# Two heads per step in an attention stage, with probabilities turned by a diagonal matrix and values transposed

### What does this kernel compute?

```python
def neighbourhood_attention(q, k, v, kc, vc, rpb):
    ...
        s_loc = jnp.einsum('bjhd,brjchd->bhjrc', q_r, k_win).astype(jnp.float32) * scale + bias
        s_ctx = jnp.einsum('bjhd,bnhd->bhjn', q_r, kc).astype(jnp.float32) * scale
        logits = jnp.concatenate([s_loc.reshape(B_, H, GRID_W, n_loc), s_ctx], axis=-1)
        p = jax.nn.softmax(logits, axis=-1).astype(v.dtype)
        p_loc = p[..., :n_loc].reshape(B_, H, GRID_W, kr, NA_COLS)
        p_ctx = p[..., n_loc:]
        return (jnp.einsum('bhjrc,brjchd->bjhd', p_loc, v_win)
                + jnp.einsum('bhjn,bnhd->bjhd', p_ctx, vc))
...
            y_lat = neighbourhood_attention(q, k, v, kc, vc, rpb[j]) @ w_out_na[j]
        h_lat = h_lat + m_lat[:, 2] * y_lat
```

### What does the change do?

Attention becomes 16 unrolled steps; a step is two neighbouring heads and one tile of 128 queries. The 1/8 scale and a minus sign are folded into the copy of the projected queries, so the running extreme is a minimum; bias is added over the 256 latent keys by one fused instruction per head that also gives their minimum, and the minimum over context keys is a separate reduction. The exponential reads PSUM directly, with scale -1. Each head's queries and keys are read in place, the two heads from rows 0 to 63 and 64 to 127, instead of from copies. The turn is a product with a diagonal matrix that holds the reciprocal sums. The weighing has the values stationary and the turned probabilities moving, so the output comes out transposed, the two heads in PSUM partitions 0 to 63 and 64 to 127; the final transposes go. The weights of the output projection are loaded and split before attention. The bias loads of all pairs now come after those weights are split, and both bias buffers lie in what was their landing buffer. The removed lines of the three engines' attention code are the functions shown above and are cut here.

```diff
-        bias = (hidden[:, :, :, :].rearrange("p a t f -> p (a t) f"),
-                sl0[:, 0:1024].rearrange("p (i n) -> p i n", i=4))
-        prob = sl0[:, 2048:3072].rearrange("p (b n) -> p b n", b=2)
-        probT = sl0[:, 3072:4096].rearrange("p (b n) -> p b n", b=2)
-        o_nat = sl1[:, 0:2048].rearrange("p (a d) -> p a d", a=TT)
-        q_cur = sl1[:, 2048:2560].rearrange("p (b n) -> p b n", b=2)
-        k_cur = sl1[:, 2560:3584].rearrange("p (b n) -> p b n", b=2)
+        bias = sl0[:, 0:2048].rearrange("p (b i n) -> p b i n", b=2, i=4)
+        prob = (hidden[:, :, :, :].rearrange("p a t f -> p (a t f)").rearrange("p (h n) -> p h n", h=2),
+                sl1[:, 0:1024].rearrange("p (h n) -> p h n", h=2))
+        probT = sl1[:, 1024:3072].rearrange("p (u h n) -> p u h n", u=2, h=2)
+        diag = sl1[:, 3072:3584].rearrange("p (u h n) -> p u h n", u=2, h=2)
+        nmax, total, rinv = st[:, 12:16], st[:, 16:20], st[:, 20:24]
...
+            for n in (10, 11):
+                load_cols(gu1(n), cols_of(w_na, 11 - n))
             zv = zed[:, WINC - 1:WINC - 1 + GRID * GRID].rearrange("r (j k) -> j r k", k=GRID)
-            def load_bias(b, i=None):
+            sp.wait_ge(z_land, 128)
+            sp.wait_ge(gu_lo, C + 2 * (GU_L1 + 11))
+            for i in range(HEADS // 2):
+                if i >= 2:
+                    sp.wait_ge(t_s, C + 2 * (i - 1))
                 for par in range(2):
                     for qt in range(TT):
                         for r2 in range(2):
-                            row = (2 * b + par) * NDR + WINR - 1 - (2 * qt + r2)
-                            rows4 = zv[:, row:row + 4, :] if i is None else zv[:, bass.ds(i * (4 * NDR) + row, 4), :]
-                            sp.dma_start(bias[b][64 * r2:64 * r2 + 64, 2 * par + qt, :]
-                                         .rearrange("p (r k) -> p r k", k=GRID), rows4).then_inc(bias_land[b], 16)
-            sp.wait_ge(res, C + 8)
-            sp.wait_ge(z_land, 128)
-            for b in range(2):
-                if b:
-                    sp.wait_ge(gu_lo, C + 2 * (GU_L1 + 10))
-                load_bias(b)
-            with sp.Fori(1, HEADS // 4) as i:
-                for b in range(2):
-                    sp.wait_ge(t_s, i * 8 + (C + 4 * b - 4))
-                    load_bias(b, i)
-            for n, spent in ((10, (t_pv, C + 2 * HEADS)), (11, (o_tr, C + 4))):
-                sp.wait_ge(*spent)
-                load_cols(gu1(n), cols_of(w_na, n - 10))
+                            row = (2 * i + par) * NDR + WINR - 1 - (2 * qt + r2)
+                            sp.dma_start(bias[64 * r2:64 * r2 + 64, i % 2, 2 * par + qt, 0:T]
+                                         .rearrange("p (r k) -> p r k", k=GRID), zv[:, row:row + 4, :]).then_inc(bias_land[i % 2], 16)
+            sp.wait_ge(t_pv, C + AT)
...
+                pool.tensor_tensor(v, wmask[:, None, None, :].to_broadcast([P, 4, 4, GRID]), v, ALU.subtract).then_inc(t_bias, 1)
...
+                           -HD ** -0.5 if u < 2 else 1.0)
                 hi(gu1(u + 6))
+            act.wait_ge(d_used, C + FF0)
+            hi(gu1(10), na_hi)
+            act.wait_ge(gu_used, C + gu1(8).n + 1)
+            hi(gu1(11), hi_gu[:, 0, :, :])
...
+            act.wait_ge(gu_lo, C + 2 * (GU_L1 + 12))
+            def exps(u):
+                for h in range(2):
+                    act.wait_ge(t_s, C + u + 1)
+                    if u >= 2:
+                        act.wait_ge(t_tr, C + 2 * (u - 1))
+                    n = 2 * (u % 2) + h
+                    act.activation(prob[u % 2][:, h, :], score_bank(u, h), ACT.Exp, bias=nmax[:, n:n + 1], scale=-1.0,
+                                   accum_out=total[:, n:n + 1]).then_inc(t_e, 1)
+            def turned(u):
+                act.wait_ge(t_tr, C + 2 * u + 1)
+                if u >= 2:
+                    act.wait_ge(t_pv, C + u - 1)
+                act.activation(probT[:, u % 2, 0, :], ptr, ACT.Copy).then_inc(t_ptA, 1)
+            def outs(i):
+                act.wait_ge(t_pv, C + 2 * i + 2)
+                act.activation(a_hi[:, i, :], py[:, 2 + i % 2, 0:T], ACT.Copy).then_inc(o_hi, 1)
+            exps(0)
+            for u in range(AT):
+                if u + 1 < AT:
+                    exps(u + 1)
+                turned(u)
+                if u % 2 and u > 1:
+                    outs(u // 2 - 1)
+            outs(AT // 2 - 1)
...
+            lo(gu1(10), (na_hi, na_lo))
+            lo(gu1(11), (hi_gu[:, 0, :, :], lo_gu[:, 0, :, :]))
+            def scores(u):
+                if u % 2 == 0:
+                    dve.wait_ge(t_bias, C + u // 2 + 1)
+                dve.wait_ge(t_qk, C + u + 1)
+                banks, n, part = (pg[:, 0:2, :], py[:, 0:2, :])[u % 2], 2 * (u % 2), st[:, 4 * (u % 2):4 * (u % 2) + 4]
+                dve.tensor_reduce(part[:, 2:4], banks[:, :, T:2 * T], AXX, ALU.min)
+                for h in range(2):
+                    dve.tensor_tensor_reduce(out=banks[:, h, 0:T], in0=banks[:, h, 0:T], in1=bias[:, u // 2 % 2, 2 * h + u % 2, :],
+                                             scale=1.0, scalar=3.0e38, op0=ALU.add, op1=ALU.min, accum_out=part[:, h:h + 1])
+                dve.drain()
+                dve.tensor_tensor(nmax[:, n:n + 2], part[:, 0:2], part[:, 2:4], ALU.min).then_inc(t_s, 1)
+            def weights(u):
+                n = 2 * (u % 2)
+                dve.wait_ge(t_e, C + 2 * u + 2)
+                dve.reciprocal(rinv[:, n:n + 2], total[:, n:n + 2])
+                dve.drain()
+                for h in range(2):
+                    ins = dve.tensor_scalar(diag[:, u % 2, h, :], ident[:, :], rinv[:, n + h:n + h + 1], None, ALU.mult)
+                ins.then_inc(t_dg, 1)
+            def turned(u):
+                dve.wait_ge(t_tr, C + 2 * u + 2)
+                if u >= 2:
+                    dve.wait_ge(t_pv, C + u - 1)
+                dve.tensor_copy(probT[:, u % 2, 1, :], pm).then_inc(t_ptB, 1)
+            def outs(i):
+                dve.wait_ge(o_hi, C + i + 1)
+                dve.tensor_tensor(a_lo[:, i, :], py[:, 2 + i % 2, 0:T], a_hi[:, i, :].bitcast(F32), ALU.subtract).then_inc(o_lo, 1)
+            scores(0)
+            scores(1)
+            for u in range(AT):
+                weights(u)
+                if u + 2 < AT:
+                    scores(u + 2)
+                turned(u)
+                if u % 2 and u > 1:
+                    outs(u // 2 - 1)
+            outs(AT // 2 - 1)
...
+            def score(u):
+                i, rows = u // 2, slice((u % 2) * P, (u % 2) * P + P)
+                if u >= 2:
+                    pe.wait_ge(t_e, C + 2 * (u - 1))
+                for half, keys in ((0, k_lat), (1, k_ctx)):
+                    for h in range(2):
+                        d = slice(HD * h, HD * h + HD)
+                        mm = pe.matmul(score_bank(u, h)[:, half * T:half * T + T], q_all[d, i, rows], keys[d, i, :],
+                                       start=True, stop=True)
+                mm.then_inc(t_qk, 1)
+            def turn(u):
+                pe.wait_ge(t_dg, C + u + 1)
+                for h in range(2):
+                    if u:
+                        pe.wait_ge(*((t_ptA, C + u), (t_ptB, C + u))[h])
+                    for kt in range(4):
+                        mm = pe.matmul((ptr, pm)[h][:, kt * P:kt * P + P], prob[u % 2][:, h, kt * P:kt * P + P], diag[:, u % 2, h, :],
+                                       start=True, stop=True)
+                    mm.then_inc(t_tr, 1)
+            def weigh(u):
+                i, cols_ = u // 2, slice((u % 2) * P, (u % 2) * P + P)
+                pe.wait_ge(t_ptA, C + u + 1)
+                pe.wait_ge(t_ptB, C + u + 1)
+                if i >= 2:
+                    pe.wait_ge(o_lo, C + i - 1)
+                    for h in range(2):
+                        d = slice(HD * h, HD * h + HD)
+                        mm = pe.matmul(py[d, 2 + i % 2, cols_], v_all[:, kt, (2 * i + h) * HD:(2 * i + h) * HD + HD],
+                                       probT[:, u % 2, h, kt * P:kt * P + P], start=kt == 0, stop=kt == 3)
+            score(0)
+            score(1)
+            for u in range(AT):
+                if u >= 2:
+                    weigh(u - 2)
+                if u + 2 < AT:
+                    score(u + 2)
+                turn(u)
+            weigh(AT - 2)
+            weigh(AT - 1)
+            project_rows(gu1(11), 0, cols_=lambda kt: (hi_gu[:, 0, kt, :], lo_gu[:, 0, kt, :]), halves=(o_lo, C + 1))
+            project_rows(gu1(10), 1, cols_=lambda kt: (na_hi[:, kt, :], na_lo[:, kt, :]), tile_done=True)
```

More of the change, by code:

```diff
@@ L218, in backbone @@
         a_mix_lo = lo_d[:, :, :, :].rearrange("p a b d -> p (a b d)").rearrange("p (k t) -> p k t", k=KD)
+        na_hi, na_lo = a_mix_hi, a_mix_lo
         yc_hi = hi_d[:, 1, :, :].rearrange("p b d -> p (b d)").rearrange("p (m t) -> p m t", m=4)
@@ L263, in backbone @@
         v_ev = sem("v_ev", "act")
```

(163 more changed lines are left out.)

### What did one profiled run look like?

The page is one execution under the profiler, slowest core; times in us unless marked ns, Lnnn a source line. Parts: engine busy times, 40 slices in busy tenths (PEclk is TensorE's granted clock), DMA queues, the critical chain, the costliest instruction groups (busy, mean ns, idle before and its releaser), DMA issues.

```text
span 2168.2 us, 28272 instructions
## 1 busy us (share of the span) xinstructions
PE 2056.1 (95%) x9578; PEld 1634.8 (75%) x9578; DVE 1480.5 (68%) x1503; ACT 1180.6 (54%) x1098; POOL 45.0 (2%) x43
## 2 busy tenths in 40 slices
PE   4999999999999999967999999999999999999996
PEld 2777777777888956656777878788787878878784
DVE  4355544444554344457889888898988889888885
ACT  3133343434334333334767767676776767677673
POOL 0000210000000101000000000000000000000000
PEclk8999999999999955578999999999999999999998
DMA  9641897868534301245999999999999999999992
GB/s 317 233 156 59 295 309 265 289 217 273 190 117 156 98 20 29 63 169 171 366 337 339 366 319 366 317 366 347 338 366 318 367 315 368 346 337 368 323 368 93
DMA packets 419992, 566.75 MB, mean 261 GB/s; under 512 B 33378, under 2 KB 337184, under 8 KB 419936
## 3 DMA queue, kind: packets, MB, share of 16 engines
q1 hardware_dynamic: 418720, 561.95, 76.7%
q0 software_dynamic: 1216, 4.02, 0.5%
HBM read 560.87 MB, written 5.04 MB: 261 GB/s over the span
## 4 chain that ended last, share of the span: by engine, by line
PE 87%; DVE 4%; issue 3%; DMA 2%; ACT 1%; DVEq 1%; SPq 1%; POOL 0%; ACTq 0%; POOLq 0%
PE pg L1368 16%; PE pg L1370 16%; PE pg L1369 16%; PE py L1368 8%; PE py L1370 8%; PE py L1369 8%; PE pg L1652 3%; PE py L1667 2%; PE turn_mix L1356 2%; PE py L1727 2%; PE py L1756 1%; PE turn_mix L1659 1%; PE turn_mix L1456 1%; DVE lo_gu L836 1%; PE turn_mix L1363 1%
## 5 line engine op out<-in xcount | busy, mean ns | idle before, releaser
L836 DVE TENSOR_TENSOR lo_gu<-raw_gu,hi_gu 128x2048 fp32r<-128x2048 f32 x332 | 759.5, 2292 | 294.7 <-ACT hi_gu L519 290.9
L519 ACT ACTIVATE hi_gu<-raw_gu 128x2048 fp32r<-128x2048 f32 x332 | 633.0, 1912 | 137.3 <-DMA raw_gu<-in_w_ff_up_dram 73.6
L1368 PE MATMUL pg<-hi_gu,a_hi 128*128 128x512 f32 x1368 | 553.0, 404 | 7.1 <-DVE a_lo L887 2.9
L1370 PE MATMUL pg<-lo_gu,a_hi 128*128 128x512 f32 x1368 | 536.4, 392 | 0.0
L1369 PE MATMUL pg<-hi_gu,a_lo 128*128 128x512 f32 x1368 | 535.3, 391 | 0.0
L845 DVE TENSOR_TENSOR lo_d<-raw_d,hi_d 128x2048 fp32r<-128x2048 f32 x148 | 339.7, 2295 | 27.2 <-ACT hi_d L532 25.7
L532 ACT ACTIVATE hi_d<-raw_d 128x2048 fp32r<-128x2048 f32 x148 | 283.1, 1913 | 70.2 <-PE py L1370 69.7
L1368 PEld LDWEIGHTS pg<-hi_gu,a_hi 128*128 128x128 f32 x1368 | 258.0, 189 | 71.7 <-issue 19.2
L1370 PEld LDWEIGHTS pg<-lo_gu,a_hi 128*128 128x128 f32 x1368 | 257.8, 188 | 55.9
L1369 PEld LDWEIGHTS pg<-hi_gu,a_lo 128*128 128x128 f32 x1368 | 258.6, 189 | 51.3 <-issue 1.9
L1368 PE MATMUL py<-hi_d,hT 128*128 128x512 f32 x680 | 269.9, 397 | 13.0 <-DVE hT L951 12.9
(11 more groups left out here) (219 smaller groups left out, 1945.9 us busy)
## 6 DMA issues: line engine op xcount, KB each, us to landing
raw_gu<-in_we_gate_dram SPq DMA_DIRECT2D x252, 512.0 KB, 7.7
raw_gu<-in_we_up_dram SPq DMA_DIRECT2D x252, 512.0 KB, 8.9
raw_d<-in_we_down_dram SPq DMA_DIRECT2D x126, 1024.0 KB, 6.9
raw_gu<-in_w_mod_dram SPq DMA_DIRECT2D x96, 512.0 KB, 5.8
raw_gu<-in_w_ff_gate_dram SPq DMA_DIRECT2D x44, 512.0 KB, 7.7
raw_gu<-in_w_ff_up_dram SPq DMA_DIRECT2D x44, 512.0 KB, 8.6
raw_d<-in_w_ff_down_dram SPq DMA_DIRECT2D x22, 1024.0 KB, 10.4
raw_gu<-in_w_qkv_dram SPq DMA_DIRECT2D x40, 512.0 KB, 4.7
```

Source lines behind the costliest of these rows:

```text
L519: act.activation(hi_gu[:, u.slot, 4 * h:4 * h + 4, :], raw_gu[:, u.raw_slot, 4 * h:4 * h + 4, :], ACT.Copy).then_inc(gu_hi, 1)
L836: dve.tensor_tensor(lo_gu[:, u.slot, k, :], raw_gu[:, u.raw_slot, k, :], hi_gu[:, u.slot, k, :].bitcast(F32), ALU.subtract).then_inc(gu_lo, 1)
L1368: pe.matmul(dst, a[0], b[0], start=first, stop=False)
L1370: return pe.matmul(dst, a[0], b[1], start=False, stop=last)
```

### How fast was the old version?

| | us |
|---|---|
| median of 3 runs | 2167.08 (2165.5 to 2169.37) |
| the profiled execution, its own time | 2169.96 |
| its span | 2168.2 |
| PE busy in the span | 2056.1 (95%) |
| DVE busy in the span | 1480.5 (68%) |
| ACT busy in the span | 1180.6 (54%) |
| first score product starts | 761.6 |
| first product of the output projection starts | 924.65 |

### What happened to the run time?

New time over old: 0.961, so faster.

The changed kernel takes 2083.35 us (2078.26 to 2084.11), the kernel before 2166.29 us on the same chip: ratio 0.961, 95% interval 0.9592 to 0.9629, so 83 us are gone. The profiled executions have spans of 2081.4 and 2168.2 us, 86.8 us apart, and mean granted clocks of 0.981 and 0.944.

A forecast was written before the change was run, and what follows sets the result against it. TensorE at its low clock was taken to bound attention. Steps of about 5.2 us, 83 us in all, plus some 12 us turn 163 us into about 95, 68 less: 2100 us predicted, range 2080 to 2137.

The forecast's parts named there:

- 2085 us if the clock stayed high throughout: Whole kernel: about 2085 us if TensorE's clock stays high throughout attention, against 2100 us predicted.
- A denser stream lifts the clock for most of the stage: Attention: denser TensorE work raises the clock for most of the stage, about 5.2 us a step on average, 83 in all.
- At the high clock TensorE needs 3.4 us a step and VectorE takes over: Attention step at the high clock: TensorE needs 3.4 us, so VectorE paces at 4 us a step.
- Bias loads, said to pace similarly: Attention at the high clock: bias loads pace similarly to VectorE's 4 us a step.
- The two heads overlap: Scores (row groups) and weighing (column groups): two heads run side by side; low-clock step 1.7 + 3.4 + 1.7 = 6.8 us.
- Filling, draining and the bias chain cost 12 us: Attention's ends: filling, draining and the earlier bias chain add some 12 us to the steps' 83 us.
- 163 us become 95: First score to output projection: 163 us becomes about 95, 68 us less; everything behind simply moves up.
- The final transposes and the weight load leave the path: End of attention: the final transposes and the weight load with its split leave the path; no separate size given.
- The way to slower: Attention: heads do not overlap, clock stays 0.50; 10.7 us a step, 171 against 149, kernel 2183 us; slower had chance 0.05.

### Why was the prediction right, and where its steps were off?

The prediction was 2100 us with a range of 2080 to 2137, and 2085 us if the clock stayed high throughout. The kernel took 2083.35 us, 83 us less than before. The mechanism, a clock that rises, was right; one step of the working, what TensorE needs at the high clock and which engine then paces, was not, and that 2085 lies so near is partly luck, as told below.

The main cause is TensorE's clock. Before, attention ran at the 1.2 GHz level (granted clock 0.50) from its first microseconds to its end while the profile called TensorE 100% busy; after, it ran at 2.4 GHz from 770 us on. Widening the narrow weighing products, which moved 64 columns against each load of 128 weight columns, was enough to bring the clock back in the old kernel: with these products alone widened to 128 columns, half of them unused, it went from 2167.0 to 2115.1 us, 51.9 of the 83 us, and its clock rose to 1.00. The changed kernel has this width too, but which of its parts lifts the clock there was not isolated: with its product turn made a transpose again, or its two heads' products issued one head after the other, the clock stayed up for most of the stage. The other 31.8 us are the restructuring, taken in this order, and two traces divide them. Against that widened kernel, the changed one ends attention 20.7 us earlier (859.8 against 839.0 us) and waits 11.4 us less between attention and the output projection (13.4 against 2.0 us), since the projection's weights are already loaded and split.

Point by point:

- *A denser stream lifts the clock for most of the stage.* Right, and underestimated: the forecast allowed 5.2 us a step on average; the clock was low for only a few microseconds of the filling and the turns came every 4.33 us on average (774.47 to 835.07, 14 steps). The product turn, a part of that denser stream, was not needed: with true transposes put back into the changed kernel (division left out) it took 2072.2 us and the clock was mostly 1.00, though it dipped to 0.85 for a while. With the product turn alone in the old kernel the clock rose late or not at all, 2158 to 2166 us in half of the executions and 2193 to 2195 us in the others.
- *At the high clock TensorE needs 3.4 us a step and VectorE takes over.* This step failed. TensorE needs 4.07 us: the eight turn products take 1.98 us where 1.7 was priced, scores 1.06 and weighing 1.02 us where 0.85 each was priced. Where the 0.67 us come from was not followed up. TensorE paces most steps, eight of the 14. VectorE was busy 3.4 us a step (46.97 us in the 14) where 4 was priced. It holds TensorE up most in three steps of 5.3 to 5.4 us, where one of its small instructions ends only as GpSimd finishes a mask. Without what these three lose the mean would be about the 4.07 us that TensorE needs, an estimate. So the 4 us a step behind the 2085 came near the measured 4.33 by luck: it was priced on VectorE's work, and what was measured is TensorE's work and a delay that the forecast did not have. Bias loads, said to pace similarly, are not on this chain.
- *The two heads overlap.* Right. Issued one head after the other, the weighing takes 1.51 us instead of 1.02, and the kernel 2084.0 us, no more than the changed one within its spread. For the scores the trace shows the products of the two heads start mostly 6 to 7 ns apart, and both heads take 1.06 us where one head alone took 1.07 in the old kernel at the high clock; the overlap did not go away with the order, so what it is worth to the end stays open.
- *Filling, draining and the bias chain cost 12 us.* Right in size: from first score to projection it is 80.6 us, and 16 steps of 4.33 are 69.3, which leaves 11.3 us. Of this nothing was bias loads: they are on no part of the chain from the first score on. Some 2 us of the filling were again a small instruction of VectorE beside a mask.
- *163 us become 95.* They became 80.6; the difference of 14 is nearly all the step, 4.33 us against the 5.2 that allowed for stretches at the low clock. The output projection gained 3 us more by starting at the high clock, which the forecast left out.
- *The final transposes and the weight load leave the path.* Half right: the load and split did, 12.9 us became 2.0. The transposes were never on it; in the old kernel they ran while TensorE waited for those weights, whose loading began at 911.8 us as the last attention product ended.
- *The way to slower*, no overlap and a low clock, came about in neither half.

### What carries over to other kernels?

When a stage shows TensorE fully busy and a granted clock of 0.50, price its work at the other level first. A change that widens the moving side of its narrowest products is a cheap thing to try: in this one kernel it cost 0.11 us an iteration at the low clock and gave 52 us. Run such a change alone before a restructuring is credited with the gain. And once the clock is up, look again at what was added to lift it: in the old kernel with wider weighing the product turn cost 10 us. In the changed kernel it also carries the division, which would have to go elsewhere.

### What was not expected of the hardware?

One program gave two groups of times. The old kernel with its turns as products left the low clock in the middle of attention in the traced execution (2164.6 us); five of its ten executions took 27 us or more longer than the other five, and by their times and mean clocks (0.942 to 0.944 against 0.959 to 0.963) they stayed at the low level, though none of them was traced.

VectorE and GpSimd got in each other's way. Timeline of the changed kernel, GpSimd masking a bias block and VectorE's combining of two numbers per partition, between three turns of TensorE (start us, us, engine, line, op, out<-in):

```profile
782.61 2.05 PE L1638 MATMUL turn_mix<-raw_gu 128*128 128x128 f32 x16
783.89 2.35 POOL L494 TENSOR_TENSOR raw_gu<-wmask,raw_gu 128x1024 f32<-128x1024 f32 x1 [9.56 <-DMA raw_gu<-skewed_bias]
784.27 1.99 DVE L1138 TENSOR_TENSOR st<-st 128x2 f32<-128x2 f32 x1
787.88 2.05 PE L1638 MATMUL turn_mix<-raw_gu,hidden 128*128 128x128 f32 x16 [1.13 <-DVE raw_gu L1146]
789.28 0.16 DVE L1138 TENSOR_TENSOR st<-st 128x2 f32<-128x2 f32 x1
791.95 2.05 PE L1638 MATMUL turn_mix<-raw_gu 128*128 128x128 f32 x16
```

The tiny operation takes 0.16 us when it runs alone and 1.99 us when GpSimd works; it ends as GpSimd does, at 786.2 us. It is as long in two more steps (2.15 us from 793.61 and 2.03 us from 803.11) and ends each time within 0.02 us of a mask. TensorE, whose next turn needs what VectorE does after it, is held up: 5.27 us pass between the turns at 782.61 and 787.88 us, and 4.07 between the next two. The three steps are 1.2 to 1.4 us longer than 4.07 each, nearly 4 us together. The Trainium skill, GPSIMD Engine Reference, section Specifications, says that the two engines share SBUF interfaces, with contention for VectorE instructions that have two SBUF inputs, which the combining of two numbers has; the trace agrees (1.99 against 0.16 us). In the filling VectorE's two builds of a diagonal matrix (L1146) took 2.57 us together beside a mask, against 0.48 us without one. Moving the mask elsewhere was not tried.
